# A retention prefix state computed in a stage of its own, or inside the normalisation loop

## The chip, the cores and the metric

The kernel runs on the 8 NeuronCores of one Trainium2 chip. Each core works alone on half a sequence: 4 batch entries times 2 halves of 2048 tokens. The metric is the device time of the slowest core in microseconds. TensorE is called PE here, VectorE DVE, ScalarE ACT, GpSimd POOL and SyncE SP. PE, DVE, ACT and POOL each work through their own instructions in program order and meet through semaphores; SP and POOL issue the DMA transfers.

## The reference

One layer of a decoder. With `h = RMSNorm(x)` and `z = h @ W_in` (9728 columns):

- retention (4 heads, key width 128, value width 256, chunks of 128 tokens) on the columns `rq, rk, rv, rg` of `z`. The keys are rotated by position and weighted by a decay; the running state of a head is `state = state * gamma^128 + sum over the chunk of (k * k_decay)^T v`, and each chunk's queries meet the state of the chunks before it
- dilated sliding-window attention in three head groups on `aq, ak, av`
- both branches gated and merged, `x + (...) @ W_o`; then an MLP with squared ReLU, then a gated per-layer embedding.

A core that owns the second half of a sequence needs, besides its own 2048 tokens, the first 2048 (`x_pre`): the attention windows reach back into them, and the retention state at the middle of the sequence is the decayed sum over their 16 chunks. This sum is the prefix state `R32`, 128 x 1024 in fp32 (4 heads of 128 x 256). Cores that own a first half are given zeros for `x_pre` and run the same program.

## The kernel before

`build_program` is one straight program without loops on the chip. `Sched` records, for every tile, who wrote and who read it last; `S.op` and `S.dma` put the semaphore waits that follow from this ahead of the instruction, on the engine that issues it. A DMA that writes a tile waits at its issue for the tile's last writer too, so several loads under one tracker (`Trk`) go one after the other, and the issuing engine stands still between them.

`pipeline(n, stages, skews)` writes out the software pipelines: at step s it calls the stages in reverse order of the list, each for tile s minus its skew. The order of the calls is the order of the instructions on every engine. Nothing reorders them later.

The stages, with their start in the profile:

1. **Norm stage** (L309 to L359, from 0 us). Three weight blocks for the attention (`wK`, `wV`, `wQ`, 1024 KB each as bf16) are requested on POOL. Then 32 tiles of 128 tokens, 16 of `x_pre` and 16 of `x_own`, go through `a_s0` (load by SP; sum of squares on ACT, L341; two small POOL instructions in `rstd_pool`, L230 and L233; scaling on DVE, L344) and, two steps later, `a_s1` (8 transposes on PE, L263; copy to `hT_pre` or `hT_own` on ACT, L355). The xt ring has 3 buffers. Then a barrier.
2. **Attention** (from 127 us), three groups of a key/value pipeline and a query pipeline each.
3. **Merge** (from 758 us). The retention weights `Wr` (3072 columns, 6 loads under one tracker on POOL) come in, while 16 tiles of attention results are merged.
4. **Prefix stage** (L658 to L753, from 873 us). `R32` is set to zero. Then 16 steps: `p0` multiplies the tile's `hT_pre` with the key columns and the two halves of the value columns of `Wr` (three groups of 8 matmuls, into the PSUM banks pz0, pz2 and ps0) and has SP load two position tables; `p1` copies the values to SBUF on ACT (L709, L710), rotates the keys in two DVE instructions that read PSUM (L676, L678) and two POOL instructions (L681, L713); `pu0` and `pu1` make two small matmuls each (L729) and add them to `R32` in two DVE instructions each (L736). A barrier follows, and the room of `hT_pre` is given up.
5. **Own retention stage** (from 1022 us): the same work and much more for the 16 own tiles, in a pipeline of 11 stages that starts from `R32` (L764).
6. **Gates, output projection, MLP, embedding** (from 1318 us), which the change doesn't touch.

The PSUM has 8 banks, one for each of pz0 to pz2, pt, ps0, ps1, po0 and po1. The norm stage uses pt and po1 for its transposes; the other six are free in it.

Before, `pipeline(NT, [pu1, p0, pu0, p1], [3, 0, 3, 1])` writes a prefix step in the order p1, pu0, p0, pu1.

Of the kernel before, what the change touches and what calls it, by code (L numbers as in the profile page):

```python
# [15 lines left out]
NT = 16  # L16
GAMMAS = [1.0 - 2.0 ** (-5.0 - h) for h in range(4)]
# [121 lines left out]
def swap_view(ap, nh):  # L139
    a = ap.ap  # L140
    return bass.AP(ap.tensor, ap.offset + 64, [list(a[0]), [128, nh], [-64, 2], [1, 64]])


def hv(ap, nh, w):
    return ap.rearrange("p (h w) -> p h w", h=nh, w=w)


def build_program(stop_after=None):
    nc = bass.Bass("TRN2", target_bir_lowering=False)
# [7 lines left out]
    w_in = din("w_in", [D, 9728])  # L157
# [14 lines left out]
    rcos = din("rcos", [4096, 128])  # L172
    rsin = din("rsin", [4096, 128])
# [3 lines left out]
    rtab = din("rtab", [128, 12])  # L177
# [13 lines left out]
    ges = ExitStack()  # L191
    with ges:
        S = Sched(nc, ges)
# [51 lines left out]
        hT_pre = mk_alloc(pes, "left")("hT_pre", [128, 8, TOK], BF16)  # L245

        def mm_group(out_ap, pairs, reads, out_trk):
            def fn():
                n = len(pairs)
                ins = None  # L250
                for i, (l, r) in enumerate(pairs):
                    ins = nc.tensor.matmul(out_ap, l, r, start=(i == 0), stop=(i == n - 1))  # L252
                return ins
            S.op(S.pe, fn, reads=reads, writes=[out_trk])
# [12 lines left out]
        def pipeline(n, stages, skews=None):  # L267
            skews = skews or list(range(len(stages)))
            for step in range(n + max(skews)):
                for f, sk in reversed(list(zip(stages, skews))):  # L270
                    i = step - sk
                    if 0 <= i < n:
                        f(i)
# [30 lines left out]
        def finish():  # L304
            S.barrier()
            for so in S.dsems:
                S.sp.h.wait_ge(so.sem, so.val)

        aes = ExitStack()  # L309
        ges.enter_context(aes)  # L310
        aa = mk_alloc(aes, "right")
        wK = aa("wK", [128, 8, 512], BF16)
        wV = aa("wV", [128, 8, 512], BF16)
        wQ = aa("wQ", [128, 8, 512], BF16)
        wK_t, wV_t, wQ_t = Trk("wK"), Trk("wV"), Trk("wQ")
        for dst_, dst_t_, col0_ in ((wK, wK_t, 4608 + 2 * 512), (wV, wV_t, 6144 + 2 * 512), (wQ, wQ_t, 3072 + 2 * 512)):
            S.dma(S.pool, dst_[:], w_in[:, col0_:col0_ + 512].rearrange("(c p) n -> p c n", p=128), dst_t_, writes=[dst_t_])
        with ExitStack() as es:
            ra = mk_alloc(es, "right")
            gmix_b = ra("gmix_b", [128, D], F32)  # L320
            gmix_t = Trk("gmix")
            S.dma(S.sp, gmix_b[:], bcast_rows(g_mix, D), gmix_t, writes=[gmix_t])
            tmp = {"ss": Ring(ra, "ss", [128, 1], F32, 2), "sd": Ring(ra, "sd", [128, 1], F32, 2),
                   "rs": Ring(ra, "rs", [128, 1], F32, 2), "xn": Ring(ra, "xn", [128, D], BF16, 2)}
            xt = Ring(ra, "xt", [128, D], F32, 3)
            tmp["xn"] = Ring(ra, "xn3", [128, D], BF16, 3)
            hpre_t = Trk("hpre")
            hown_t = Trk("hown")
            ctxA = {}

            def a_s0(t):
                src = x_pre if t < NT else x_own
                tt = t % NT
                xa, xa_t = xt.next()
                S.dma(S.sp, xa[:], src[tt * 128:(tt + 1) * 128, :], xa_t, writes=[xa_t])
                ss, ss_t = tmp["ss"].next()
                sd, sd_t = tmp["sd"].next()
                rs, rs_t = tmp["rs"].next()
                xn, xn_t = tmp["xn"].next()
                junk, junk_t = junkr.next()  # L340
                S.op(S.act, lambda: nc.scalar.activation(out=junk[:], in_=xa[:], func=AF.Square, accum_out=ss[:, 0:1]),  # L341
                     reads=[xa_t], writes=[ss_t, junk_t])
                rstd_pool(rs[:, 0:1], ss[:, 0:1], 1.0 / D, 1, ss_t, sd[:, 0:1], sd_t, rs_t)
                S.op(S.dve, lambda: nc.vector.scalar_tensor_tensor(out=xn[:], in0=xa[:], scalar=rs[:, 0:1], in1=gmix_b[:],  # L344
                                                                   op0=ALU.mult, op1=ALU.mult),
                     reads=[xa_t, rs_t, gmix_t], writes=[xn_t])
                ctxA[t] = (xn, xn_t)

            def a_s1(t):
                xn, xn_t = ctxA.pop(t)  # L350
                tt = t % NT
                k = t % 2
                transposes(xn[:], 8, xn_t, ptb[k], ptb_t[k])
                dstT = hT_pre if t < NT else hT_own
                S.op(S.act, lambda: nc.scalar.copy(out=dstT[:, :, tt * 128:(tt + 1) * 128],  # L355
                                                   in_=ptb[k].rearrange("p (c t) -> p c t", c=8)),
                     reads=[ptb_t[k]], writes=[hpre_t if t < NT else hown_t])
            pipeline(2 * NT, [a_s0, a_s1], [0, 2])
            S.barrier()  # L359
            if stop_after == "A":  # L360
                dbg_dump(hT_own[:].rearrange("p c t -> p (c t)"), 16384, True, ra)
                finish()
                return nc
# [285 lines left out]
        with ExitStack() as es:  # L649
# [5 lines left out]
            S.dma(S.sp, MT[:], mt_tab[:, :], rc_t, writes=[rc_t])  # L655
            S.dma(S.sp, rt[:], rtab[:, :], rc_t, writes=[rc_t])
            S.dma(S.sp, gn_b[:], bcast_rows(ret_gn, D), rc_t, writes=[rc_t])
            R32 = ra("R32", [128, 1024], F32)  # L658
            R32_t = Trk("R32")
            S.op(S.pool, lambda: nc.gpsimd.memset(R32[:], 0.0), writes=[R32_t])  # L660
            RD = 5
            rcr = Ring(ra, "rc", [128, 128], F32, 3)
            rsr = Ring(ra, "rs_", [128, 128], F32, 3)
# [22 lines left out]
            BS = (ps[1], ps_t[1])  # L686
# [52 lines left out]
                            reads=[bank[1], R32_t], writes=[R32_t])  # L739
                return r0, r1, upd  # L740

            p0, p1, pupd = mk_stages(hT_pre, False, 0)
            PB = (po[0], po_t[0])

            def pu0(t):
                pupd(t, 0, BS)

            def pu1(t):
                pupd(t, 1, PB)
                rx.pop((False, t))  # L750
            pipeline(NT, [pu1, p0, pu0, p1], [3, 0, 3, 1])
            S.barrier()
            pes.close()  # L753

            with ExitStack() as es3:
# [470 lines left out]
```

How the kernel before makes its waits and increments, by code:

```python
    def _wait(self, eng, deps):  # L80
        for so, v in deps.items():
            if so is eng.prog and eng is self.pe:
                continue
            if eng.seen.get(so, 0) >= v:
                continue
            eng.h.wait_ge(so.sem, v)
            eng.seen[so] = v
# [10 lines left out]
    def op(self, eng, fn, reads=(), writes=()):  # L98
        self._wait(eng, self._deps(reads, writes))
        ins = fn()
        eng.prog.val += 1
        ins.then_inc(eng.prog.sem, 1)
        self._mark((eng.prog, eng.prog.val), reads, writes)
# [1 line left out]
    def dma(self, eng, out, in_, owner, reads=(), writes=()):  # L105
        self._wait(eng, self._deps(reads, writes))
        if owner.dsem is None:
            owner.dsem = {}
        kind = "sw" if eng is self.pool else "hw"
        if kind not in owner.dsem:
            owner.dsem[kind] = self._sem("d", 16)
            self.dsems.append(owner.dsem[kind])
        so = owner.dsem[kind]
        ins = eng.h.dma_start(out=out, in_=in_)
        so.val += 16
        ins.then_inc(so.sem, 16)
        self._mark((so, so.val), reads, writes)
# [186 lines left out]
        def finish():  # L304
            S.barrier()
            for so in S.dsems:
                S.sp.h.wait_ge(so.sem, so.val)
```

## Time and profile before

| | us |
|---|---|
| median of 2 runs | 2427.59 (2407.18 and 2447.99) |
| profiled execution, its own time | 2405.54 |
| its span, first to last instruction, slowest core | 2404.5 |
| spans of the 8 cores | 2386.4 to 2404.5 |
| mean granted clock of TensorE, by core | 0.877 to 0.880 |
| PE busy | 1722.7 (72%) |
| DVE busy | 924.8 (38%) |
| ACT busy | 749.2 (31%) |
| POOL busy | 880.2 (37%) |

The busy times are sums over stages that have different limits, so they say little of any one of them; a matmul's time in the profile contains its passage through the array, so that matmuls overlap each other. In the timeline rows further down, "x16" means 16 instructions merged into one row, and the bracket tells how long the engine had been idle before and which engine's instruction ended that.

### The profile page before, as it was taken

The page shows a single profiled execution, that of the slowest core. Times are in us where ns is not written, and L with a number is a line of the kernel's source. Part 1 is how long each engine was busy: PE and PEld are TensorE (multiplying, and loading weights), DVE is VectorE, ACT ScalarE, POOL GpSimd, SP SyncE. Part 2 cuts the span into 40 slices and gives each one's busy share as a digit, 9 for nine tenths or more (in the row PEclk, how much of TensorE's full clock was granted, in tenths as well). Part 3 has the DMA queues.
Part 4 walks back from the last instruction along what each step waited for, and adds up shares of the span by engine and source line. Part 5 has one row for each costly group of instructions (what it writes and reads, how often), then busy time and mean ns, then how long its engine had stood idle before and what let it go on. Part 6 is the DMA issues. An engine that isn't in the chain of part 4 may idle for free.

```text
span 2404.5 us, 30739 instructions; the slowest of 8 cores (2386.4 to 2404.5 us)
## 1 busy us (share of the span) xinstructions
PE 1722.7 (72%) x8708; PEld 845.5 (35%) x8708; DVE 924.8 (38%) x1641; ACT 749.2 (31%) x2006; POOL 880.2 (37%) x974
## 2 busy tenths in 40 slices
PE   1389658767863047798776058887859999999977
PEld 1256434334332023244443023333423333333333
DVE  2445554554563123333333023333413333333354
ACT  4644563474472011123334112222321111111132
POOL 2256654664562442244333111111122322233255
PEclk9999978987985568899887578989989999999999
DMA  8511313313114840000000640000432522222023
GB/s 176 167 39 34 63 59 74 65 49 81 32 46 125 169 141 16 7 19 9 7 3 6 100 81 7 10 7 3 140 53 35 80 36 36 36 36 36 1 55 104
DMA packets 114118, 134.74 MB, mean 56 GB/s; under 512 B 8864, under 2 KB 88352, under 8 KB 113824
## 3 DMA queue, kind: packets, MB, share of 16 engines
q0 software_dynamic: 42608, 45.72, 12.6%
q1 hardware_dynamic: 71344, 87.07, 11.7%
q8 instruction: 73, 1.20, 0.2%
q14 instruction: 93, 0.76, 0.1%
HBM read 155.00 MB, written 23.46 MB: 74 GB/s over the span
## 4 chain that ended last, share of the span: by engine, by line
PE 56%; DVE 12%; issue 10%; DMA 9%; POOL 7%; ACT 5%; DVEq 1%; POOLq 0%; ACTq 0%; SPq 0%
PE pz L252 33%; PE ps L252 15%; DMA sb_Wr<-w_in 4%; DVE sb_x_all L1076 3%; PE pt L263 2%; POOL sb_tA L455 2%; DVE sb_tB L452 1%; PE po L252 1%; POOL sb_ot L1145 1%; DMA scr_att<-sb_ut 1%; PE po L263 1%; ACT sb_junk L860 1%; POOL sb_m L961 1%; DMA sb_mg<-scr_att 1%; DMA sb_xt<-x_pre 1%
## 5 line engine op out<-in xcount | busy, mean ns | idle before, releaser
L1076 DVE TENSOR_TENSOR sb_x_all<-ps,sb_x_all 128x512 f32<-128x512 f32 x256 | 177.0, 692 | 351.8 <-PE ps L252 341.7
L252 PE MATMUL ps<-sb_wdn,sb_aT 128*128 128x512 bf16 x1024 | 251.1, 388 | 35.8 <-POOL sb_aT L1069 19.1
L1069 POOL TENSOR_TENSOR sb_aT<-sb_rl 128x512 bf16<-128x512 f32 x128 | 132.9, 1038 | 314.4 <-ACT sb_rl L1068 314.4
L252 PE MATMUL pz<-sb_Wr,sb_hT_own 128*128 128x512 bf16 x896 | 244.0, 433 | 5.3 <-issue 2.4
L252 PE MATMUL pz<-sb_actT,sb_wu 128*128 128x512 bf16 x1024 | 225.1, 382 | 15.8 <-DMA sb_wu<-w_up 15.8
L455 POOL TENSOR_TENSOR sb_tA<-sb_tA,sb_tB 128x512 f32<-128x512 f32 x117 | 148.4, 1269 | 200.5 <-DVE sb_tB L452 200.5
L1068 ACT ACTIVATE sb_rl<-pz 128x512 f32<-128x512 f32 x128 | 76.6, 598 | 414.6 <-PE pz L252 407.7
L457 DVE TENSOR_TENSOR sb_qkf<-sb_tA,sb_rs 128x512 bf16<-128x512 f32 x117 | 92.8, 793 | 186.4 <-POOL sb_tA L455 184.5
L252 PEld LDWEIGHTS ps<-sb_wdn,sb_aT 128*128 128x128 bf16 x1024 | 91.2, 98 | 195.7 <-issue 135.2
L252 PEld LDWEIGHTS pz<-sb_actT,sb_wu 128*128 128x128 bf16 x1024 | 100.7, 98 | 138.8 <-issue 19.6
L429 ACT ACTIVATE sb_junk<-pz 128x128 bf16<-128x128 f32 x468 | 124.0, 287 | 65.4 <-PE pz L252 65.2
L252 PEld LDWEIGHTS pz<-sb_Wr,sb_hT_own 128*128 128x128 bf16 x896 | 96.9, 110 | 131.1 <-issue 59.2
L252 PE MATMUL pz<-sb_wQ,sb_hT_own 128*128 128x512 bf16 x384 | 109.2, 437 | 21.7 <-DVE sb_tB L452 21.7
L961 POOL TENSOR_TENSOR sb_m<-sb_m 128x512 bf16<-128x512 f32 x32 | 40.5, 1264 | 218.1 <-DVE sb_m L959 218.1
L429 ACT ACTIVATION_READ_ACCUMULATOR sb_junk<-pz 128x1 f32 x468 | 102.0, 218 | 0.0
L252 PE MATMUL pz<-sb_wK,sb_hT_own 128*128 128x512 bf16 x384 | 92.8, 385 | 10.1 <-DVE sb_tB L452 4.7
L252 PE MATMUL pz<-sb_Wr,sb_hT_pre 128*128 128x512 bf16 x256 | 75.4, 461 | 33.8 <-DVE sb_rtB L678 31.1
L681 POOL TENSOR_TENSOR sb_kf<-sb_rtA,sb_rtB 128x512 bf16<-128x512 f32 x32 | 40.6, 1269 | 149.5 <-DVE sb_rtB L678 149.1
L736 DVE SCALAR_TENSOR_TENSOR sb_R<-sb_R,ps 128x256 f32<-128x256 f32 x96 | 40.3, 420 | 129.6 <-PE ps L729 124.4
L953 ACT ACTIVATE sb_gr<-sb_t 128x512 f32<-128x512 f32 x64 | 40.3, 631 | 150.8 <-DVE sb_t L950 150.8
L950 DVE TENSOR_TENSOR sb_t<-pz,sb_bg_b 128x512 f32<-128x512 f32 x48 | 33.1, 692 | 127.0 <-PE pz L252 118.2
L230 POOL TENSOR_SCALAR sb_sd<-sb_ss 128x1 f32<-128x1 f32 x64 | 15.4, 241 | 176.6 <-ACT sb_junk L341 72.3
(186 smaller groups left out, 3176.4 us busy)
## 6 DMA issues: line engine op xcount, KB each, us to landing
sb_xt<-x_own SPq DMA_DIRECT2D x32, 512.0 KB, 3.9
scr_att<-sb_ut SPq DMA_DIRECT2D x48, 264.0 KB, 2.1
sb_mg<-scr_att SPq DMA_DIRECT2D x16, 792.0 KB, 6.4
sb_Wr<-w_in POOLq DMA_DIRECT2D x10, 1024.0 KB, 8.8
sb_xt<-x_pre SPq DMA_DIRECT2D x16, 512.0 KB, 7.6
sb_wu<-w_up POOLq DMA_DIRECT2D x8, 1024.0 KB, 9.2
sb_wdn<-w_down POOLq DMA_DIRECT2D x8, 1024.0 KB, 13.3
y<-sb_ot SPq DMA_DIRECT2D x16, 512.0 KB, 2.7
```

Source lines behind the costliest of these rows:

```text
L252: ins = nc.tensor.matmul(out_ap, l, r, start=(i == 0), stop=(i == n - 1))
L263: ins = nc.tensor.transpose(dst[:, off + k * 128:off + (k + 1) * 128], src_ap[:, k * 128:(k + 1) * 128], ident[:])
L429: ins = nc.scalar.activation(out=junk[:, h * 128:(h + 1) * 128], in_=z[:, h * 128:(h + 1) * 128], func=AF.Square, accum_out=ss4[:, h:h + 1])
L455: S.op(S.pool, lambda: nc.gpsimd.tensor_tensor(out=tA[:], in0=tA[:], in1=tB[:], op=ALU.add), reads=[tA_t, tB_t], writes=[tA_t])
L457: S.op(S.dve, lambda: nc.vector.tensor_tensor(out=hv(of[:], 4, 128), in0=hv(tA[:], 4, 128), in1=rs4[:].unsqueeze(2).to_broadcast([128, 4, ...
L681: S.op(S.pool, lambda: nc.gpsimd.tensor_tensor(out=of[:], in0=tA[:], in1=tB[:], op=ALU.add), reads=[tA_t, tB_t], writes=[of_t])
L736: S.op(S.dve, lambda: nc.vector.scalar_tensor_tensor(out=R32[:, h * 256:(h + 1) * 256], in0=R32[:, h * 256:(h + 1) * 256], scalar=gC, in1= ...
L953: S.op(S.act, lambda: nc.scalar.activation(out=gr[:], in_=t0[:], func=AF.Sigmoid), reads=[t0_t], writes=[gr_t])
L961: S.op(S.pool, lambda: nc.gpsimd.tensor_tensor(out=m[:, c0:c0 + 512], in0=m1[:], in1=m2[:], op=ALU.add), reads=[m1_t, m2_t], writes=[m_t])
L1068: S.op(S.act, lambda: nc.scalar.activation(out=r1[:], in_=pz[bank][:], func=AF.Relu), reads=[pz_t[bank]], writes=[r1_t])
L1069: S.op(S.pool, lambda: nc.gpsimd.tensor_tensor(out=aT[:, j, tg * 512:(tg + 1) * 512], in0=r1[:], in1=r1[:], op=ALU.mult), reads=[r1_t], wr ...
L1076: S.op(S.dve, lambda: nc.vector.tensor_tensor(out=x1_all[:, t, c0:c0 + 512], in0=ps[hf][:], in1=x1_all[:, t, c0:c0 + 512], op=ALU.add), re ...
```

## The change

The prefix stage goes, with its barrier. Its work is written into the norm stage's pipeline: `pp0` is the former `p0` on a weight tile `WrKV` of its own (1536 columns in three loads under one tracker, requested on POOL ahead of `wK`, `wV` and `wQ`), `pp1` the former `p1`, `ppu` the former `pu0` and `pu1`. The matmuls, DVE, ACT and POOL instructions of a tile are the same in number, shape and operands, and the banks are the same. `R32` is now allocated and set to zero on POOL ahead of the weight loads. `Wr` is still loaded whole in the merge stage, since the own retention stage uses its 3072 columns.

The new pipeline writes each step s in this order: `pp1` for tile s-5, `ppu(.,0)` for s-7, `pp0` for s-4, `ppu(.,1)` for s-7, `a_s1` for s-2, `a_s0` for s. The four new stages run only for the 16 tiles of `x_pre`, so `pp0` is there in steps 4 to 19, and steps 23 to 33 are as before.

```diff
--- before.py
+++ after.py
@@ -306,6 +306,11 @@
             for so in S.dsems:
                 S.sp.h.wait_ge(so.sem, so.val)
 
+        res = ExitStack()
+        ges.enter_context(res)
+        R32 = mk_alloc(res, "right")("R32", [128, 1024], F32)
+        R32_t = Trk("R32")
+        S.op(S.pool, lambda: nc.gpsimd.memset(R32[:], 0.0), writes=[R32_t])
         aes = ExitStack()
         ges.enter_context(aes)
         aa = mk_alloc(aes, "right")
@@ -313,8 +318,6 @@
         wV = aa("wV", [128, 8, 512], BF16)
         wQ = aa("wQ", [128, 8, 512], BF16)
         wK_t, wV_t, wQ_t = Trk("wK"), Trk("wV"), Trk("wQ")
-        for dst_, dst_t_, col0_ in ((wK, wK_t, 4608 + 2 * 512), (wV, wV_t, 6144 + 2 * 512), (wQ, wQ_t, 3072 + 2 * 512)):
-            S.dma(S.pool, dst_[:], w_in[:, col0_:col0_ + 512].rearrange("(c p) n -> p c n", p=128), dst_t_, writes=[dst_t_])
         with ExitStack() as es:
             ra = mk_alloc(es, "right")
             gmix_b = ra("gmix_b", [128, D], F32)
@@ -324,6 +327,88 @@
                    "rs": Ring(ra, "rs", [128, 1], F32, 2), "xn": Ring(ra, "xn", [128, D], BF16, 2)}
             xt = Ring(ra, "xt", [128, D], F32, 3)
             tmp["xn"] = Ring(ra, "xn3", [128, D], BF16, 3)
+            WrKV = ra("WrKV", [128, 8, 1536], BF16)
+            WrKV_t = Trk("WrKV")
+            for k in range(3):
+                S.dma(S.pool, WrKV[:, :, k * 512:(k + 1) * 512],
+                      w_in[:, 512 + k * 512:512 + (k + 1) * 512].rearrange("(c p) n -> p c n", p=128), WrKV_t, writes=[WrKV_t])
+            for dst_, dst_t_, col0_ in ((wK, wK_t, 4608 + 2 * 512), (wV, wV_t, 6144 + 2 * 512), (wQ, wQ_t, 3072 + 2 * 512)):
+                S.dma(S.pool, dst_[:], w_in[:, col0_:col0_ + 512].rearrange("(c p) n -> p c n", p=128), dst_t_, writes=[dst_t_])
+            prt = ra("prt", [128, 12], F32)
+            prt_t = Trk("prt")
+            S.dma(S.sp, prt[:], rtab[:, :], prt_t, writes=[prt_t])
+            prc = Ring(ra, "prc", [128, 128], F32, 3)
+            prs = Ring(ra, "prs", [128, 128], F32, 3)
+            ptA = Ring(ra, "ptA", [128, 512], F32, 2)
+            ptB = Ring(ra, "ptB", [128, 512], F32, 2)
+            pkf = Ring(ra, "pkf", [128, 512], BF16, 3)
+            pkd = Ring(ra, "pkd", [128, 512], BF16, 3)
+            pvr = Ring(ra, "pv", [128, 1024], BF16, 5)
+            PBK, PBV0, PBV1 = (pz[0], pz_t[0]), (pz[2], pz_t[2]), (ps[0], ps_t[0])
+            PKV = [(ps[1], ps_t[1]), (po[0], po_t[0])]
+            px = {}
+
+            def pp0(t):
+                rc, rc_tk = prc.next()
+                rs_, rs_tk = prs.next()
+                S.dma(S.sp, rc[:], rcos[t * 128:(t + 1) * 128, :], rc_tk, writes=[rc_tk])
+                S.dma(S.sp, rs_[:], rsin[t * 128:(t + 1) * 128, :], rs_tk, writes=[rs_tk])
+                for bk, c0 in ((PBK, 0), (PBV0, 512), (PBV1, 1024)):
+                    mm_group(bk[0][:], [(hT_pre[:, c, t * 128:(t + 1) * 128], WrKV[:, c, c0:c0 + 512]) for c in range(8)],
+                             [WrKV_t, hpre_t], bk[1])
+                px[t] = dict(tab=(rc, rc_tk, rs_, rs_tk))
+
+            def pp1(t):
+                X = px[t]
+                rc, rc_tk, rs_, rs_tk = X["tab"]
+                v, v_t = pvr.next()
+                S.op(S.act, lambda: nc.scalar.copy(out=v[:, 0:512], in_=PBV0[0][:]), reads=[PBV0[1]], writes=[v_t])
+                S.op(S.act, lambda: nc.scalar.copy(out=v[:, 512:1024], in_=PBV1[0][:]), reads=[PBV1[1]], writes=[v_t])
+                tA, tA_t = ptA.next()
+                tB, tB_t = ptB.next()
+                kf, kf_t = pkf.next()
+                kd, kd_t = pkd.next()
+                z = PBK[0]
+                cb = rc[:].unsqueeze(1).to_broadcast([128, 4, 128])
+                sb_ = rs_[:].rearrange("p (a f) -> p a f", a=2).unsqueeze(1).to_broadcast([128, 4, 2, 64])
+                S.op(S.dve, lambda: nc.vector.tensor_tensor(out=hv(tA[:], 4, 128), in0=hv(z[:], 4, 128), in1=cb, op=ALU.mult),
+                     reads=[PBK[1], rc_tk], writes=[tA_t])
+                S.op(S.dve, lambda: nc.vector.tensor_tensor(out=tB[:].rearrange("p (h a f) -> p h a f", h=4, a=2),
+                                                            in0=swap_view(z[:], 4), in1=sb_, op=ALU.mult),
+                     reads=[PBK[1], rs_tk], writes=[tB_t])
+                S.op(S.pool, lambda: nc.gpsimd.tensor_tensor(out=kf[:], in0=tA[:], in1=tB[:], op=ALU.add),
+                     reads=[tA_t, tB_t], writes=[kf_t])
+                S.op(S.pool, lambda: nc.gpsimd.tensor_tensor(out=hv(kd[:], 4, 128), in0=hv(kf[:], 4, 128),
+                                                             in1=prt[:, 0:4].unsqueeze(2).to_broadcast([128, 4, 128]), op=ALU.mult),
+                     reads=[kf_t, prt_t], writes=[kd_t])
+                X.update(v=(v, v_t), kd=(kd, kd_t))
+
+            def ppu(t, pr):
+                X = px[t]
+                kd, kd_t = X["kd"]
+                v, v_t = X["v"]
+                bank = PKV[pr]
+
+                def kvmm():
+                    ins = None
+                    for hh in range(2):
+                        h = 2 * pr + hh
+                        ins = nc.tensor.matmul(bank[0][:, hh * 256:(hh + 1) * 256], kd[:, h * 128:(h + 1) * 128],
+                                               v[:, h * 256:(h + 1) * 256], start=True, stop=True)
+                    return ins
+                S.op(S.pe, kvmm, reads=[kd_t, v_t], writes=[bank[1]])
+                for hh in range(2):
+                    h = 2 * pr + hh
+                    gC = float(GAMMAS[h] ** 128)
+                    S.op(S.dve, lambda: nc.vector.scalar_tensor_tensor(
+                        out=R32[:, h * 256:(h + 1) * 256], in0=R32[:, h * 256:(h + 1) * 256], scalar=gC,
+                        in1=bank[0][:, hh * 256:(hh + 1) * 256], op0=ALU.mult, op1=ALU.add),
+                        reads=[bank[1], R32_t], writes=[R32_t])
+                if pr == 1:
+                    px.pop(t)
+
+            def pre_only(f, *a):
+                return lambda t: f(t, *a) if t < NT else None
             hpre_t = Trk("hpre")
             hown_t = Trk("hown")
             ctxA = {}
@@ -355,7 +440,7 @@
                 S.op(S.act, lambda: nc.scalar.copy(out=dstT[:, :, tt * 128:(tt + 1) * 128],
                                                    in_=ptb[k].rearrange("p (c t) -> p c t", c=8)),
                      reads=[ptb_t[k]], writes=[hpre_t if t < NT else hown_t])
-            pipeline(2 * NT, [a_s0, a_s1], [0, 2])
+            pipeline(2 * NT, [a_s0, a_s1, pre_only(ppu, 1), pre_only(pp0), pre_only(ppu, 0), pre_only(pp1)], [0, 2, 7, 4, 7, 5])
             S.barrier()
             if stop_after == "A":
                 dbg_dump(hT_own[:].rearrange("p c t -> p (c t)"), 16384, True, ra)
@@ -655,9 +740,6 @@
             S.dma(S.sp, MT[:], mt_tab[:, :], rc_t, writes=[rc_t])
             S.dma(S.sp, rt[:], rtab[:, :], rc_t, writes=[rc_t])
             S.dma(S.sp, gn_b[:], bcast_rows(ret_gn, D), rc_t, writes=[rc_t])
-            R32 = ra("R32", [128, 1024], F32)
-            R32_t = Trk("R32")
-            S.op(S.pool, lambda: nc.gpsimd.memset(R32[:], 0.0), writes=[R32_t])
             RD = 5
             rcr = Ring(ra, "rc", [128, 128], F32, 3)
             rsr = Ring(ra, "rs_", [128, 128], F32, 3)
@@ -739,17 +821,6 @@
                             reads=[bank[1], R32_t], writes=[R32_t])
                 return r0, r1, upd
 
-            p0, p1, pupd = mk_stages(hT_pre, False, 0)
-            PB = (po[0], po_t[0])
-
-            def pu0(t):
-                pupd(t, 0, BS)
-
-            def pu1(t):
-                pupd(t, 1, PB)
-                rx.pop((False, t))
-            pipeline(NT, [pu1, p0, pu0, p1], [3, 0, 3, 1])
-            S.barrier()
             pes.close()
 
             with ExitStack() as es3:
```

## Rows read from the trace of the kernel before

**Rows 1.** The page: shares of the chain that ended last, by engine.

```profile
PE 56%; DVE 12%; issue 10%; DMA 9%; POOL 7%; ACT 5%; DVEq 1%; POOLq 0%; ACTq 0%; SPq 0%
```

**Rows 2.** Windows, prefix stage: window, length, busy time by engine, clock, DMA.

```profile
873.30:1022.20 148.90, 111.33 (x448) 46.85 (x448) 45.29 (x96) 18.78 (x32) 38.24 (x34) 0.86 0.07 20
```

**Rows 3.** Timeline, a prefix step: start, length, engine, operation [idle before <-what ended it].

```profile
942.61 3.61 PE L252 MATMUL pz<-sb_Wr,sb_hT_pre 128*128 128x512 bf16 x16 [2.25 <-DVE sb_rtB L678]
...
946.32 0.59 ACT L709 CAST sb_v<-pz 128x512 bf16<-128x512 f32 x1 [5.66 <-PE pz L252]
...
947.79 0.38 PE L729 MATMUL po<-sb_v,sb_kd 128*128 128x256 bf16 x2
...
948.34 0.94 DVE L736 SCALAR_TENSOR_TENSOR sb_R<-sb_R,po 128x256 f32<-128x256 f32 x2 [5.03 <-PE po L729]
949.21 0.68 DVE L676 TENSOR_TENSOR sb_rtA<-pz,sb_rc 128x512 f32<-128x512 f32 x1
...
950.63 5.30 PE L252 MATMUL pz<-sb_Wr,sb_hT_pre 128*128 128x512 bf16 x16 [2.25 <-DVE sb_rtB L678]
```

**Rows 4.** Timeline, first instructions of the prefix stage, and its end.

```profile
873.30 0.95 POOL L660 MEMSET sb_R<- 128x1024 f32 x1 [4.66 <-DMA scr_o<-sb_oTt]
873.32 4.89 PE L252 MATMUL pz<-sb_Wr,sb_hT_pre 128*128 128x512 bf16 x16 [2.70 <-DMA scr_o<-sb_oTt]
...
883.82 6.45 PE L252 MATMUL pz<-sb_Wr,sb_hT_pre 128*128 128x512 bf16 x16 [3.88 <-DVE sb_rtB L678]
...
1007.22 3.61 PE L252 MATMUL pz<-sb_Wr,sb_hT_pre 128*128 128x512 bf16 x16 [2.25 <-DVE sb_rtB L678]
...
1022.24 7.24 PE L252 MATMUL pz<-sb_Wr,sb_hT_own 128*128 128x512 bf16 x24 [2.41 <-issue]
...
1031.05 5.34 PE L252 MATMUL pz<-sb_Wr,sb_hT_own 128*128 128x512 bf16 x24
```

**Rows 5.** Timeline, norm stage: the transposes of one tile and what follows.

```profile
81.67 1.01 PE L263 MATMUL po<-sb_ident,sb_xn 128*128 128x128 bf16 x8 [2.20 <-ACT sb_junk L341]
...
112.20 1.01 PE L263 MATMUL po<-sb_ident,sb_xn 128*128 128x128 bf16 x8 [2.17 <-DVE sb_xn L344]
...
113.36 1.01 ACT L355 COPY sb_hT_own<-po 128x1024 bf16<-128x1024 bf16 x1 [1.12 <-PE po L263]
114.26 1.06 ACT L341 ACTIVATE sb_junk<-sb_xt 128x1024 bf16<-128x1024 f32 x1
...
116.77 1.28 DVE L344 SCALAR_TENSOR_TENSOR sb_xn<-sb_xt,sb_rs,sb_gmix_b 128x1024 bf16<-128x1024 f32 x1 [1.90 <-POOL sb_rs L233]
```

**Rows 6.** Timeline of PE, two bursts that begin after a pause.

```profile
518.49 0.27 PE L575 MATMUL ps<-sb_vaug,sb_P 128*128 128x129 bf16 x1 [4.80 <-DVE sb_ut L585]
...
520.68 3.62 PE L252 MATMUL pz<-sb_wQ,sb_hT_own 128*128 128x512 bf16 x8
...
525.36 1.89 PE L252 MATMUL pz<-sb_wQ,sb_hT_own 128*128 128x512 bf16 x8
...
1441.97 0.61 PE L263 MATMUL pt<-sb_ident,sb_m 128*128 128x128 bf16 x8 [2.66 <-POOL sb_m L961]
1442.42 5.30 PE L252 MATMUL pz<-sb_Wr,sb_hT_own 128*128 128x512 bf16 x16
```

**Rows 7.** Timeline of the start: weight loads' issue and the first tiles.

```profile
15.58 0.91 POOL L114 DMA_DIRECT2D sb_wK<-w_in  x1 [0.36 <-issue]
...
17.35 0.89 POOL L114 DMA_DIRECT2D sb_wQ<-w_in  x1
18.32 0.19 POOL L230 TENSOR_SCALAR sb_sd<-sb_ss 128x1 f32<-128x1 f32 x1
...
23.99 1.00 ACT L355 COPY sb_hT_pre<-po 128x1024 bf16<-128x1024 bf16 x1
```

**Rows 8.** Timeline of POOL: one of six serial weight loads.

```profile
796.37 0.87 POOL L114 DMA_DIRECT2D sb_Wr<-w_in  x1 [7.86 <-DMA sb_Wr<-w_in]
```

**Rows 9.** DMA view, first 145 us: issue, count, KB each, us to landing.

```profile
sb_wK<-w_in POOLq DMA_DIRECT2D x1, 1024.0 KB, 15.5
```

## The prediction

> **What bounds the kernel now.** I read the chain of waits first. PE makes up 56% of it [rows 1], and in the two stretches that matter the causes differ, so each is read by itself. The windows view gives the prefix stage 148.9 us, with PE busy 111.3 of them, DVE 45.3, ACT 18.8, POOL 38.2, at a granted clock of 0.86 [rows 2]. Its timeline shows a step in which PE makes 24 matmuls of 512 columns and then idles 2.25 us: the DVE update of `R32` (0.94) waits for the last of them, the two rotation instructions stand behind it, and the next step's first group waits for the second of those, as it frees pz0 [rows 3]. A step is 8.02 us (942.61 to 950.63). In some steps part of the matmuls runs at 1.2 GHz instead of 2.4: 16 of them then take 5.30 instead of 3.61 us.
>
> The norm stage is bound by nobody's work, but by a relay. From a tile's transposes the way leads over the ACT copy to the square sum that stands behind it, over POOL to the DVE scaling, 4.57 us from 112.20 to 116.77 [rows 5]. The transposes of that step don't depend on it, only those two steps later, so steps follow each other every 3.05 us (81.67 to 112.20 are ten) and PE idles 2.2 of them [rows 5]. Into this idle time the change writes 24 matmuls per tile.
>
> **What is saved.** From the first matmul of the prefix stage to that of the own stage 873.32 to 1022.24 = 148.9 us go [rows 4]. The own stage then begins on the spot at which the prefix stage began, and inherits its first wait: DVE's rotation had to wait for constants and position tables, and the second step's matmuls began 10.5 us after the first (873.32 to 883.82), against 8.8 in the own stage (1022.24 to 1031.05), whose tables were early. That is 1.7 us back. **Saved: 147.2 us.** The loads of `Wr` stay, and stay hidden by the merge: the fourth of the six goes out at 796.37 in turns of 8.73 us [rows 8], so the last lands near 822, and the merge ends at 873 [rows 4]. The moved instructions are the same in number, so their busy time is no gain; the gain can only come from lying beside something.
>
> **What a step of the new loop costs.** I follow the orders written by the pipeline. PE: (updates), 24 matmuls, 2 small ones, 8 transposes. ACT: value copies, copy to `hT_pre`, square sum. POOL: two rotation instructions, two for the norm. DVE: **rotation of tile s-5, four updates, scaling of tile s; then the next step's rotation**. In program order this closes a ring: the rotation of the next step frees pz0 and stands behind the scaling on DVE; the scaling needs the square sum of this step; this stands on ACT behind the copy of the transposes; and the transposes stand on PE behind the 24 matmuls. Nothing in it overlaps. The relay that the norm stage hid by two steps of skew is now waited for once a step. Piece by piece, from the first of 24 matmuls:
> - to the small pair 942.61 to 947.79 = 5.18 at full clock, and 0.22 for two matmuls of 256 columns (half the 0.216 us of one of 512, twice): **5.40** [rows 3]
> - transposes to scaling: 4.57 [rows 5], less 0.40, as 8 transposes take 0.61 rather than 1.01 behind matmuls at the full clock [rows 5, 6]: **4.17**
> - scaling to rotation on DVE: 1.28 of the instruction, less the 0.07 by which a follower starts early (948.34 + 0.94 against 949.21): **1.21** [rows 3, 5]
> - rotation to PE: 949.21 to 950.63 = **1.42** [rows 3].
>
> Together 12.20 us at full clock, with PE idle for about 6.1 of them. What that pause costs in clock no row shows for this pattern. Below: nothing, as in the step from 942.61, behind a pause of 2.25 [rows 3]. The gate stage loses 5.30 - 3.61 = 1.69 in each of its steps, behind 2.66 of idle and transposes [rows 3, 6]; prefix steps mostly lose the same. Behind 3.88 idle one step took 6.45, a loss of 2.84 [rows 4]. In the attention, behind 4.80 idle, everything from 518.49 ran at the lower level for 5.8 us, which loses 2.9 (the 8 matmuls at 520.68 take 3.62, those at 525.36 1.89) [rows 6]. I take **1.9**: the gate steps are the repeated case of a dense burst begun by transposes or full-width matmuls, and the longer pause pulls upward. The ends, 0 and 2.9, are kept. A step is then **14.1 us**.
>
> What lies beside it at no cost: the two value copies (0.59 each, behind the square sum, 3 us ahead of the group that needs the bank) [rows 3]; the updates, which end before the scaling can start; POOL's two rotation instructions, early in the step. The tables' loads go ahead of the x load in SP's queue and wait for a rotation two steps back, so x is issued two steps, 28 us, before its use; that covers even slow landings. If this cover were gone, it would be the landing less 28 us.
>
> **The start.** `WrKV` comes in three loads under one tracker, so POOL stands still for two of them, and the norm of the first tile, on POOL too, waits. `R32`'s zeroing moves the first issue from 15.58 to 16.5 (0.95) [rows 4, 7]; two turns of 0.87 + 7.86 [rows 8] bring the third to 34.0; it and the three attention weights take four issues of 0.89, and the first norm runs at 37.6 instead of 18.32, that is 19.3 us late [rows 7]. `pp0` of step 4 needs the copy of tile 1, which ended at 24.99 and now at 44.3, and the third load, landed at about 42.5. It starts at **44.5**. A first load as slow as the 15.5 us of `wK` [rows 9] would make this 51. The Trainium skill, DMA: Bandwidth & Descriptors, Anatomy of one DMA, fits a load as 2.0 us plus bytes over 436 GB/s; as an estimate that is 4.4 us for 1024 KB, and the sum would be 8.7 us lower by it. The measured turn of 8.73 disagrees and decides.
>
> **The sum.** Step 19's matmuls start at 44.5 + 15 x 14.1 = 256.0, its transposes 7.3 later at 263.3. Before, these transposes (tile 17) started at 81.67 [rows 5]: 181.6 us later. What follows is as before, but for the draining of the last tiles in steps 20 to 22: 1.2 for two value copies and some 1.8 for updates that no longer hide in steps of 3.05, 3.0 in all. Against **184.6 added** stand 147.2 saved: **+37.4 us**. On the profiled execution's 2405.5 this gives **2443 us**, 1.6% more. The median shown, 2427.6, is of two runs 41 us apart, the lower of which (2407) fits the profiled one; I work from that level.
>
> **The rivals.**
> - *The clock stays low for longer* (slower, 2459). Place: the first matmuls of every step. The 2.9 us of the attention instead of 1.9 make a step 15.1: +16. It ends above 2% if the loss exceeds 2.6 us a step. For it: the pauses most like the new one in length (3.88 and 4.80) lost 2.84 and 2.9. Against: those bursts open with small matmuls or at a stage's start, and the gate steps, all 16 alike, lose 1.69. Its extreme is a burst wholly at 1.2 GHz: 3.9 more than my step, 2505. Chances 0.27 and 0.04.
> - *The stages overlap as intended* (faster, 2346). If the relay hid behind the matmuls, a step would cost what a prefix step costs at full clock, 8.02: 16 x 6.1 = 97 less. The Trainium skill, Perfetto Trace Analysis, Optimization Strategy, says that stretches with different most-contended engines may gain from being interleaved. Here it would need DVE to rotate before it scales, and the written order forbids it; DVE has 45 busy us in this work, so capacity is not the question. The change breaks even at 11.8 us a step. Chance 0.07.
> - *The clock never falls*, 12.2 a step: 2412. A pause of 6 us is against it. Chance 0.05.
> - *The own stage can't start earlier*, since `Wr` or the merge holds it: then nothing would be saved. The loads were over by about 822 us, 50 before the stage could begin, so I leave it under 0.02.
>
> **How the numbers follow.** My forecast, a serial loop of 13.6 to 14.9 us, has 0.57; its own range is 2435 to 2456. About 2% (48 us) is what a measurement of this kernel can tell from no change. Slower by more: the first rival with both its parts, 0.31, and 0.04 of my own case's upper edge with the slow first load: 0.35. Faster by more: 0.05 of the overlap. Within: 0.60. The range goes from 2412, the loop at full clock, to 2475: 2459, with 7 for the slow load and 9 for the other ends.
>
> **What would show it.** In the changed profile: steps of about 14 us in the norm stage; PE's first group of each step released by the rotation, and DVE's scaling by POOL; PE idle 6 us a step; the first group of 512-column matmuls at 44 to 51 us; the attention starting at about 312 us instead of 128; the own stage's first matmul where the prefix stage's was, relative to the merge's end. I am wrong if steps take under 12 us (the ring isn't closed), if the clock row shows full speed, or if the loads take the first 60 us. The step that I trust least is the loss in clock.

## The result, and the profile after

The changed kernel takes 2444.9 us (median of 11 runs) against 2408.9 for the kernel before (median of 10 on the same chips). The ratio is **1.0159, with a 95% interval of 1.0139 to 1.0180**. A few executions of every kernel were disturbed and took longer (up to 2624 us): the medians given here and below hold all runs, the ratios only the undisturbed ones. The forecast was 2443 us, +1.6%, within 2% of no change, and that is where it is: a small loss, clear of noise.

The profiled execution has a span of 2439.0 us, 34.5 more than before; the forecast was 37.4. The windows view cuts the new norm stage where its 24-matmul groups begin and where the last of them is nearly done (columns: window, its length, busy time with count of PE, weight loads, DVE, ACT and POOL, granted clock, DMA share, GB/s):

```profile
0.00:52.30 52.30, 2.02 (x16) 1.58 (x17) 3.85 (x3) 6.43 (x9) 11.37 (x22) 1.00 0.66 111
52.30:263.00 210.70, 121.92 (x537) 54.20 (x548) 58.39 (x96) 47.94 (x77) 46.37 (x62) 0.76 0.29 71
263.00:316.60 53.60, 18.61 (x143) 13.27 (x143) 23.45 (x29) 29.64 (x43) 13.40 (x31) 0.58 0.33 99
```

In 210.7 us PE has 122 busy, DVE 58, ACT 48, POOL 46. No engine is full; the prefix stage alone had 75% for PE [rows 2]. The granted clock is 0.76 against 0.86. The timeline of one step tells why (start, length, engine, operation, idle before and what ended it):

```profile
203.20 5.32 PE L252 MATMUL pz<-sb_WrKV,sb_hT_pre 128*128 128x512 bf16 x15 [5.72 <-DVE sb_ptB L376]
...
208.36 1.89 PE L252 MATMUL ps<-sb_WrKV,sb_hT_pre 128*128 128x512 bf16 x8
...
210.08 0.38 PE L396 MATMUL po<-sb_pv,sb_pkd 128*128 128x256 bf16 x2
...
210.30 0.61 PE L263 MATMUL po<-sb_ident,sb_xn 128*128 128x128 bf16 x8
...
211.00 1.01 ACT L440 COPY sb_hT_pre<-po 128x1024 bf16<-128x1024 bf16 x1 [10.45 <-PE po L263]
211.91 1.06 ACT L426 ACTIVATE sb_junk<-sb_xt 128x1024 bf16<-128x1024 f32 x1
...
213.22 0.19 POOL L230 TENSOR_SCALAR sb_sd<-sb_ss 128x1 f32<-128x1 f32 x1 [7.52 <-ACT sb_junk L426]
213.56 0.55 POOL L233 TENSOR_TENSOR sb_rs<-sb_sd,sb_nhalf 128x1 f32<-128x1 f32 x1
...
214.22 1.29 DVE L429 SCALAR_TENSOR_TENSOR sb_xn<-sb_xt,sb_rs,sb_gmix_b 128x1024 bf16<-128x1024 f32 x1 [2.63 <-POOL sb_rs L233]
215.42 0.68 DVE L374 TENSOR_TENSOR sb_ptA<-pz,sb_prc 128x512 f32<-128x512 f32 x1
216.03 0.68 DVE L376 TENSOR_TENSOR sb_ptB<-pz,sb_prs 128x512 f32<-128x512 f32 x1
```

It is the ring of the prediction, in one column: matmuls, transposes, copy, square sum, two POOL instructions, scaling, and only then the rotation of the next step (L374, L376), which stands behind the scaling. ACT's copy waited 10.45 us for the transposes, and DVE's scaling 2.63 for POOL. PE next starts at 216.85. These are three of PE's first groups, seen alone:

```profile
80.06 5.45 PE L252 MATMUL pz<-sb_WrKV,sb_hT_pre 128*128 128x512 bf16 x16 [6.07 <-DVE sb_ptB L376]
...
216.85 5.32 PE L252 MATMUL pz<-sb_WrKV,sb_hT_pre 128*128 128x512 bf16 x16 [5.72 <-DVE sb_ptB L376]
...
257.81 5.32 PE L252 MATMUL pz<-sb_WrKV,sb_hT_pre 128*128 128x512 bf16 x16 [5.72 <-DVE sb_ptB L376]
```

PE is released by the second rotation instruction after 5.72 us of idling, and 16 matmuls take 5.32 us where 3.61 is the full clock [rows 3]. 13 steps from 80.06 to 257.81 are 13.67 us each.

The start, in POOL's timeline:

```profile
16.24 0.91 POOL L114 DMA_DIRECT2D sb_WrKV<-w_in  x1
28.24 0.88 POOL L114 DMA_DIRECT2D sb_WrKV<-w_in  x1 [11.09 <-DMA sb_WrKV<-w_in]
39.64 0.87 POOL L114 DMA_DIRECT2D sb_WrKV<-w_in  x1 [10.52 <-DMA sb_WrKV<-w_in]
...
43.21 0.19 POOL L230 TENSOR_SCALAR sb_sd<-sb_ss 128x1 f32<-128x1 f32 x1
```

and in PE's, first the stage's first 512-column matmuls, then the attention's:

```profile
52.30 5.67 PE L252 MATMUL pz<-sb_WrKV,sb_hT_pre 128*128 128x512 bf16 x16 [3.78 <-DMA sb_WrKV<-w_in]
```

```profile
316.61 3.02 PE L252 MATMUL pz<-sb_wK,sb_hT_pre 128*128 128x512 bf16 x7 [3.50 <-POOL sb_ut L476]
```

The own retention stage, where the separate prefix stage used to begin:

```profile
1057.76 6.25 PE L252 MATMUL pz<-sb_Wr,sb_hT_own 128*128 128x512 bf16 x23 [3.05 <-DMA scr_o<-sb_oTt]
...
1067.56 5.34 PE L252 MATMUL pz<-sb_Wr,sb_hT_own 128*128 128x512 bf16 x23 [1.83 <-DVE sb_rtB L760]
```

In the kernel before, the attention started here:

```profile
127.76 3.60 PE L252 MATMUL pz<-sb_wK,sb_hT_pre 128*128 128x512 bf16 x8 [2.26 <-issue]
```

The bookkeeping by these marks, against [rows 4]: the norm stage ends 188.9 us later; attention and merge take 741.1 instead of 745.6 (-4.4); the prefix stage's 148.9 are gone; from the own stage on 1381.2 instead of 1382.3 (-1.0). The sum is +34.5. The two small terms can't be called an effect of the change: over the kernels below, whose instructions there are the same, these stretches vary between 741 and 746, and between 1379 and 1396 us.

### The profile page after: what moved, and what is told of

Same layout as the page of the kernel before. It is cut to its first block, busy times and chain, and to the rows that moved or that the text cites. A ratio compares the mean times of both kernels' runs of the same rounds, so it can differ in the third digit from the quotient of the medians.

```text
span 2439.0 us, 30450 instructions; the slowest of 8 cores (2424.6 to 2439.0 us)
## 1 busy us (share of the span) xinstructions
PE 1704.4 (70%) x8557; PEld 842.7 (35%) x8708; DVE 924.0 (38%) x1641; ACT 744.7 (31%) x2006; POOL 882.0 (36%) x977
## 3 DMA queue, kind: packets, MB, share of 16 engines
q1 hardware_dynamic: 71488, 87.07, 11.4%
## 4 chain that ended last, share of the span: by engine, by line
PE 55%; DVE 11%; issue 10%; DMA 10%; POOL 7%; ACT 5%; DVEq 1%; SPq 0%; POOLq 0%; ACTq 0%
PE pz L252 33%; PE ps L252 15%; DMA sb_Wr<-w_in 4%; DVE sb_x_all L1147 3%; PE pt L263 2%; DMA sb_WrKV<-w_in 1%; POOL sb_tA L540 1%; DVE sb_tB L537 1%; PE po L252 1%; POOL sb_ot L1216 1%; PE po L263 1%; ACT sb_junk L426 1%; ACT sb_junk L931 1%; POOL sb_m L1032 1%; POOL sb_rs L233 1%
## 5 line engine op out<-in xcount | busy, mean ns | idle before, releaser
L252 PE MATMUL pz<-sb_Wr,sb_hT_own 128*128 128x512 bf16 x870 | 237.9, 431 | 11.9 <-issue 5.5
L252 PE MATMUL pz<-sb_actT,sb_wu 128*128 128x512 bf16 x1004 | 222.7, 381 | 16.6 <-DMA sb_wu<-w_up 15.5
L252 PE MATMUL pz<-sb_WrKV,sb_hT_pre 128*128 128x512 bf16 x247 | 84.0, 510 | 92.5 <-DVE sb_ptB L376 63.9
L429 DVE SCALAR_TENSOR_TENSOR sb_xn<-sb_xt,sb_rs,sb_gmix_b 128x1024 bf16<-128x1024 f32 x32 | 41.1, 1284 | 134.3 <-POOL sb_rs L233 128.8
L252 PEld LDWEIGHTS pz<-sb_WrKV,sb_hT_pre 128*128 128x128 bf16 x256 | 30.6, 124 | 142.3 <-issue 131.6
```

## Experiments

The theory: **the loss is made by the written order**, which closes a ring through all four engines. Rivals: a false wait, since `hT_pre` has one tracker for all tiles; PE and its clock as the bound; DMA at the start. Ratios are to the kernel before. The diffs shorten `pre_only(ppu, 1)` to `ppu1` and so on; a step writes the stages of the list from the last to the first.

### The scaling a step later

```diff
-pipeline(2*NT, [a_s0, a_s1, ppu1, pp0, ppu0, pp1], [0, 2, 7, 4, 7, 5])
+pipeline(2*NT, [a_s0, a_s1, ppu1, pp0, a_x, ppu0, pp1], [0, 2, 7, 4, 1, 7, 5])   # a_x: the DVE scaling, taken out of a_s0
```

> The changed kernel with one DVE instruction per tile moved: the scaling of tile s is written one step later, behind the rotation and the first updates of that step. Ring theory (the next rotation stands behind the scaling, which stands behind the transposes and the 24 matmuls): the ring is open, PE's first group then waits only for the rotation as in the old prefix stage (8.0 us) plus up to 1.7 us of half clock, so a step falls from 13.67 to 8 to 10 us, the norm stage ends 60 to 90 us earlier, and the kernel takes 2355 to 2385. Rival 'the shared tracker of hT_pre is the wait' (a group of matmuls waits for the ACT copy of a later tile, which waits for the transposes): a step stays above 12 us and the time above 2420. Rival 'PE is the bound, through its clock': little changes, 2430 to 2445.

Ratio 0.9809 (0.9779 to 0.9838); profiled span 2358.1, 80.9 less than the changed kernel. Its timeline:

```profile
133.59 3.61 PE L252 MATMUL pz<-sb_WrKV,sb_hT_pre 128*128 128x512 bf16 x16 [1.80 <-DVE sb_ptB L376]
...
134.73 1.27 POOL L379 TENSOR_TENSOR sb_pkf<-sb_ptA,sb_ptB 128x512 bf16<-128x512 f32 x1
134.88 2.20 DVE L435 SCALAR_TENSOR_TENSOR sb_xn<-sb_xt,sb_rs,sb_gmix_b 128x1024 bf16<-128x1024 f32 x1 [0.58 <-POOL sb_rs L233]
136.20 1.77 POOL L381 TENSOR_TENSOR sb_pkd<-sb_pkf,sb_prt 128x512 bf16<-128x512 bf16 x1 [0.20 <-POOL sb_pkf L379]
...
141.61 3.61 PE L252 MATMUL pz<-sb_WrKV,sb_hT_pre 128*128 128x512 bf16 x16 [1.80 <-DVE sb_ptB L376]
```

A step is 8.02 us, exactly that of the old prefix stage at full clock, and PE idles 1.80 instead of 5.72. One instruction per tile, moved, is worth 3.4% of the kernel, and turns the loss into a gain. The ring is shown, and the clock came back by itself: no group of 16 takes longer than 3.61 us once the steps are steady.

### The norm ahead of the matmuls

```diff
-[a_s0, a_s1, ppu1, pp0, ppu0, pp1], [0, 2, 7, 4, 7, 5]
+[ppu1, pp0, a_s0, a_s1, ppu0, pp1], [7, 4, 0, 2, 7, 5]
```

> The changed kernel with the order inside a step altered, nothing else: the transposes, the copy and the whole norm of tile s are written ahead of the 24 matmuls instead of behind them. Ring theory: the transposes no longer stand behind the matmuls, so the norm runs beside them; but the first group now waits for the copy just written, through the shared tracker of hT_pre, behind two value copies on ACT (0.6 + 0.6 + 1.0 us). A step of 8.5 to 11 us, time 2360 to 2400. Tracker rival: this is the worst order for it, no gain, 2430 or more.

Ratio 0.9812 (0.9790 to 0.9834), span 2352.9; the step came out shorter than the 8.5 to 11 us expected.

```profile
128.90 3.61 PE L252 MATMUL pz<-sb_WrKV,sb_hT_pre 128*128 128x512 bf16 x16 [1.80 <-DVE sb_ptB L376]
...
136.93 3.61 PE L252 MATMUL pz<-sb_WrKV,sb_hT_pre 128*128 128x512 bf16 x16 [1.80 <-DVE sb_ptB L376]
```

Cut at another place, the ring opens to the same step of 8.02 us. The wait for the copy by the shared tracker shows only in the first steps; later the rotation is the last to come.

### One tracker per tile

```diff
-hpre_t = Trk("hpre")
+hpre_ts = [Trk("hpre%d" % i) for i in range(NT)]   # pp0(t) reads tile t's, a_s1 writes its own
```

> The changed kernel with one tracker per tile of hT_pre instead of one for all, same order. Ring theory: the copy ends 5 us ahead of the rotation on which the matmuls wait, so nothing changes: step 13.7 us, time within 3 us of the changed kernel's 2445. Tracker rival: a step shortens by a microsecond or more, 2425 or less.

Ratio 1.0189 (1.0167 to 1.0212), against the changed kernel's 1.0159 (1.0139 to 1.0180). No gain, as the intervals overlap.

```profile
231.68 5.32 PE L252 MATMUL pz<-sb_WrKV,sb_hT_pre 128*128 128x512 bf16 x16 [5.72 <-DVE sb_ptB L376]
...
245.33 5.32 PE L252 MATMUL pz<-sb_WrKV,sb_hT_pre 128*128 128x512 bf16 x16 [5.72 <-DVE sb_ptB L376]
```

The step stays at 13.65 us. The false wait exists and costs nothing.

### The pause filled

```diff
-pipeline(2*NT, [a_s0, a_s1, ppu1, pp0, ppu0, pp1], [0, 2, 7, 4, 7, 5])
+pipeline(2*NT, [a_s0, fill, a_s1, ppu1, pp0, ppu0, pp1], [0, 4, 2, 7, 4, 7, 5])
+def fill(t):   # 24 matmuls of 512 columns into pz1, read by nobody, behind the transposes
+    for i in range(24): nc.tensor.matmul(pz[1][:], WrKV[:, 0, 0:128], WrKV[:, 1, 0:512], start=True, stop=True)
```

> The changed kernel with 24 matmuls of 512 columns more per step, written behind the transposes into the PSUM bank pz1 that nobody reads (5.2 us at full clock in a pause of 5.7 us). Clock theory (the pause costs 1.7 us a step at half clock): the 16 steps take about 12.0 us instead of 13.67, and the time falls by 20 to 27 us to 2418 to 2425 although PE does 384 matmuls more. If the matmuls at 5.3 us for 16 have another cause, or if a pause of under 1 us is enough to lose the clock: the same time or up to 10 us more.

Ratio 1.0081 (1.0057 to 1.0105); span 2416.4, 22.6 less than the changed kernel, with 384 matmuls more.

```profile
221.70 3.61 PE L252 MATMUL pz<-sb_WrKV,sb_hT_pre 128*128 128x512 bf16 x16 [0.54 <-DVE sb_ptB L376]
225.15 1.89 PE L252 MATMUL ps<-sb_WrKV,sb_hT_pre 128*128 128x512 bf16 x8
226.87 0.38 PE L396 MATMUL po<-sb_pv,sb_pkd 128*128 128x256 bf16 x2
227.09 0.61 PE L263 MATMUL pt<-sb_ident,sb_xn 128*128 128x128 bf16 x8
227.54 5.34 PE L448 MATMUL pz<-sb_WrKV 128*128 128x512 bf16 x24
232.72 0.38 PE L396 MATMUL ps<-sb_pv,sb_pkd 128*128 128x256 bf16 x2
233.64 3.61 PE L252 MATMUL pz<-sb_WrKV,sb_hT_pre 128*128 128x512 bf16 x16 [0.54 <-DVE sb_ptB L376]
```

The added work (227.54) leaves a pause of 0.54 ahead of the next group, and this takes 3.61 us again. A step is 11.94 us, 1.7 less. So the pause costs about 1.7 us a step through the half clock behind it, and the ring's own time at full clock is near the 12.2 us that the prediction summed.

### Three trackers for the three loads

```diff
-WrKV_t = Trk("WrKV")
+WrKV_ts = [Trk("WrKV%d" % k) for k in range(3)]   # each group of matmuls waits for its own third
```

> The changed kernel with a tracker for each of the three loads of WrKV, so that POOL issues all six weight loads in a row and the first norm follows at about 22 us instead of 43. If the start is set by the standing still of POOL, the first 512-column matmuls begin well before 52 us and the time falls by 8 to 15 us. If it is set by the landing of 3 MB of weights (my view: the last WrKV load lands at 45 to 50 us either way, now beside the x loads), they begin at 48 to 51 us and the time falls by 1 to 5 us, to 2440 to 2444.

Ratio 1.0157 (1.0131 to 1.0183): not to be told from the changed kernel. In PE's timeline:

```profile
28.29 3.33 PE L252 MATMUL pz<-sb_WrKV,sb_hT_pre 128*128 128x512 bf16 x8 [1.51 <-ACT sb_hT_pre L440]
...
39.64 3.57 PE L252 MATMUL pz<-sb_WrKV,sb_hT_pre 128*128 128x512 bf16 x8 [8.02 <-DMA sb_WrKV<-w_in]
51.35 3.57 PE L252 MATMUL ps<-sb_WrKV,sb_hT_pre 128*128 128x512 bf16 x8 [8.14 <-DMA sb_WrKV<-w_in]
```

The key group starts at 28.3, well ahead of the 48 to 51 us expected, and the first value group at 39.6, but the last value group waits till 51.35 for its weights, a microsecond before the whole lot had landed with one tracker. For the step as a whole the landing of the weights sets the start, not POOL's standing still. The attention began 4.7 us earlier than in the changed kernel (311.9); in the total this can't be seen.

### Without the prefix work

```diff
-pipeline(2*NT, [a_s0, a_s1, ppu1, pp0, ppu0, pp1], [0, 2, 7, 4, 7, 5])
+pipeline(2*NT, [a_s0, a_s1], [0, 2])
```

> The changed kernel without the prefix work: the four prefix stages aren't called, the loads stay, and R32 stays zero (the output lacks the prefix state). It measures what was saved and what the loads ahead of the norm cost, apart from the loop. By the sum: the norm stage ends at 127.8 + 24.9 = about 153 us instead of 316.6, the rest is unchanged, so 2445 - 164 = 2281 us, within 6. If the removal of the separate stage had side effects (the own stage starting slower, the merge held up), it would be 2295 or more.

It takes 2284.7 us, ratio 0.9503 (0.9474 to 0.9533), within the 6 us; span 2283.7.

```profile
151.79 3.19 PE L252 MATMUL pz<-sb_wK,sb_hT_pre 128*128 128x512 bf16 x7 [2.88 <-POOL sb_ut L476]
```

The loads ahead of the norm cost 24.0 us by themselves (151.8 against 127.8), and the loop, in the changed kernel, another 164.8. The saved stage was 148.9. With these loads ahead of the norm, the fusion gains only if its prefix work adds less than 125 us to the stage.

### Both updates first

```diff
-[a_s0, a_s1, ppu1, pp0, ppu0, pp1], [0, 2, 7, 4, 7, 5]
+[pp0, a_s0, a_s1, ppu1, ppu0, pp1], [4, 0, 2, 7, 7, 5]   # and one tracker per tile of hT_pre
```

> Both rings opened. Order inside a step: rotation and value copies, both updates, transposes and norm, then the 24 matmuls; one tracker per tile of hT_pre. With the norm written first alone a step is 8.02 us, of which PE idles 1.8 for the rotation that stands behind the update that stands behind the last matmuls. If that small ring is the bound, it goes too, and PE's own work remains (5.2 + 0.4 + 0.5 us): a step of 6.1 to 6.6 us and 2359 - 16 x 1.4 to 1.9 = 2329 to 2337 us. If an update written a little earlier only moves the wait (PE then waits for DVE's four updates, or ACT for the value copies): a step of 7.5 to 8, 2350 to 2360.

Ratio 0.9709 (0.9663 to 0.9755), span 2339.9.

```profile
116.16 3.40 PE L252 MATMUL pz<-sb_WrKV,sb_hT_pre 128*128 128x512 bf16 x15 [0.22 <-DVE sb_R L403]
...
122.18 3.61 PE L252 MATMUL pz<-sb_WrKV,sb_hT_pre 128*128 128x512 bf16 x15
...
128.41 3.61 PE L252 MATMUL pz<-sb_WrKV,sb_hT_pre 128*128 128x512 bf16 x16
...
134.86 3.40 PE L252 MATMUL pz<-sb_WrKV,sb_hT_pre 128*128 128x512 bf16 x15 [0.23 <-DVE sb_R L403]
```

Three steps are 18.70 us, 6.23 each, of which PE idles at most 0.23 (less, as the groups with x15 lack a record). Now PE bounds the loop: the rotation no longer stands behind an update that waits for the last matmuls. The edit changed two things at once, the order and the trackers, and no run parts them in this loop.

### The same, with a later start

```diff
-[pp0, a_s0, a_s1, ppu1, ppu0, pp1], [4, 0, 2, 7, 7, 5]
+[pp0, a_s0, a_s1, ppu1, ppu0, pp1], [10, 0, 2, 13, 13, 11]   # and a tracker for each load of WrKV
```

> As the kernel with the updates first, and besides: a tracker for each load of WrKV, and the prefix stages six steps later (the matmuls of tile t in step t+10 instead of t+4), so that the first ten tiles are normalised while the weights land. The matmuls begin at about 50 us, 16 steps of 6.1 to 6.6 us follow, and 8 plain steps of 3.05: the norm stage ends at 175 to 190 us instead of 317, 2300 to 2318 us. If the x loads beside six weight loads are what bounds the first ten tiles (they landed in 9 us each at the start), the matmuls begin at 65 to 75 us instead: 2320 to 2335.

Ratio 0.9669 (0.9629 to 0.9709), span 2316.3: the fastest of all that compute the prefix state. The four runs behind the ratio took 2317.3 to 2327.9 us, up to 10 above the 2300 to 2318 expected.

```profile
55.63 5.91 PE L252 MATMUL pz<-sb_WrKV,sb_hT_pre 128*128 128x512 bf16 x16
...
104.89 3.61 PE L252 MATMUL pz<-sb_WrKV,sb_hT_pre 128*128 128x512 bf16 x16
...
111.12 3.61 PE L252 MATMUL pz<-sb_WrKV,sb_hT_pre 128*128 128x512 bf16 x16
...
187.59 3.61 PE L252 MATMUL pz<-sb_wK,sb_hT_pre 128*128 128x512 bf16 x8 [3.09 <-POOL sb_ut L476]
```

The loop is the expected one, 6.23 a step, and the norm stage ends at 187.6, near the upper end of the expectation. The matmuls start at 55.6, between the two theories. ACT waited 14.7 us in all for x tiles, whose loads run beside six weight loads; this is the likely cause, which no run isolates. The rest of the miss lies behind the norm stage, in the stretches that vary between kernels.

### The kernel before, its own small ring opened

```diff
-pipeline(NT, [pu1, p0, pu0, p1], [3, 0, 3, 1])
+pipeline(NT, [p0, pu1, pu0, p1], [0, 3, 3, 1])
```

> The kernel before, its separate prefix stage kept, with one line altered: inside a prefix step both updates are written ahead of the 24 matmuls. It tells how much of the gain of the reordered fused kernels comes from the order and how much from lying beside the norm. If the small ring (rotation behind the update behind the last matmuls) costs what the fused kernels showed, a prefix step falls from 8.0 to 9.7 us (8.93 on average) to 5.6 to 6.2, the stage shrinks by 44 to 53 us and the kernel takes 2352 to 2362; the fused kernel with the late start (2326) then keeps 26 to 36 us for the fusion alone. If the clock or DVE holds the stage, it gains under 20 us: 2385 or more.

Ratio 0.9808 (0.9784 to 0.9832), median 2355.5, span 2350.8.

```profile
869.23 5.12 PE L252 MATMUL pz<-sb_Wr,sb_hT_pre 128*128 128x512 bf16 x16 [2.70 <-DMA scr_o<-sb_oTt]
...
925.36 3.62 PE L252 MATMUL pz<-sb_Wr,sb_hT_pre 128*128 128x512 bf16 x16
...
930.98 3.62 PE L252 MATMUL pz<-sb_Wr,sb_hT_pre 128*128 128x512 bf16 x16
...
971.88 6.72 PE L252 MATMUL pz<-sb_Wr,sb_hT_own 128*128 128x512 bf16 x24 [2.26 <-DVE sb_R L736]
```

A prefix step is 5.62 us, and the own stage begins 102.7 us after the prefix stage (869.23 to 971.88) instead of 148.9. So the order alone, without the fusion, is worth more than half of the best fused kernel's gain. What lying beside the norm brings is 0.9669 to 0.9808, 1.4% or some 34 us (1.0% for the one without the late start).

## Why the prediction was right, point by point

- **The ring.** Forecast from the written order; shown by two different cuts through it, each of which took the step from 13.67 to 8.02 us, and by the timeline.
- **The step**, 14.1 forecast, 13.67 measured. Matmuls to transposes 7.10 (203.20 to 210.30) against 5.40 + 1.9; transposes to scaling 3.92 against 4.17; scaling to rotation 1.20 against 1.21; rotation to PE 1.43 against 1.42. The clock's loss, the term trusted least, was 1.70, as in the gate steps [rows 6], and not the 1.9 taken or the 2.9 of the attention. So the first rival, a clock that stays low for longer, fell, and so did the clock that never falls. The filled pause shows that the pause makes the loss: without it all 16 matmuls ran at the full clock. The gate steps were a less even row than "all 16 alike": behind such a pause 14 groups took 5.30, and the one at 1427.07, behind 2.48 of idle, 3.62.
- **The start**, 44.5 forecast, 52.3 measured: this term was mis-sized by 7.8 us. I priced a turn of POOL at the 8.73 us of `Wr` [rows 8]; here the turns were 12.0 and 11.4 (16.24, 28.24, 39.64), so the first norm began 24.9 us late and not 19.3, and PE still waited for the third load. Both turns lay between the two rows that I had, 8.73 and 15.5 [rows 8, 9], and I took the low one for each. The start fell just outside the 44 to 51 us that I gave as its sign. By the Trainium skill, DMA: Bandwidth & Descriptors, Anatomy of one DMA, such a load would take 4.4 us, as an estimate; the turns of 11 to 12 us disagree.
- **Steps 4 to 19 together**: 7.8 later in the start, 6.0 less in fifteen steps; the last step's transposes began at 264.9 against 263.3. Two errors nearly cancelled, which was luck.
- **The drain**, 3.0 us forecast over the old course: 316.6 - 264.9 = 51.7 against 46.1 before, so 5.6. PE waited for DVE's updates of the last tiles.
- **The saved stage**: 147.2 forecast with a charge of 1.7 for the position tables. The second step of the own stage began 9.8 us after the first instead of 8.8 (1057.76, 1067.56), so 1.0 of it is there, too small to be seen in the total. The last rival fell too: the own stage's first matmul came 3.05 us behind PE's last work of the merge, as the prefix stage's had come 2.70 behind it.
- **The total**, +37.4 forecast and +34.5 measured: the norm stage ended 188.9 us later instead of 184.6, and the 4.4 us that attention and merge took less, which nothing in the forecast covers, hid this. That the total came so near is in part luck.
- **The overlap rival** (2346) described not this kernel but its neighbours. With the ring cut, the fused kernels took 0.9809 and 0.9812. The Trainium skill, Perfetto Trace Analysis, Optimization Strategy, says that interleaving stretches with different most-contended engines may gain: by the late start against the reordered separate stage, 0.9669 to 0.9808, the trace agrees, once the order lets the two run side by side.
- **Point of break-even**, forecast at 11.8 us a step: the filled kernel has 11.94 and is at 1.0081, so the true point lies lower, as the start and the drain cost 10 us more than I gave them.

## What to carry to other kernels

Before two pipelines are merged, write down for each engine the order of one step and follow it through to the next step: if the last instruction of one pipeline waits for the matmuls of the same step, and the first instruction of the next step stands behind it, the two run one after the other however idle the engines are. A wait belongs where its producer is already a step old, and moving a single instruction can be worth more than the fusion. And compare a fused stage with the separate one after giving both the best order: here an untouched neighbour of the change, one line in the old loop, was worth 1.9%.

## What the runs showed of the hardware beyond that

DVE and POOL slowed each other. With the scaling moved, it runs beside POOL's rotation, and takes 2.20 us instead of 1.28; the POOL instruction behind it takes 1.77 instead of 1.04 (134.88 and 136.20 in the first experiment's rows; all 9 of that stretch alike, 2.196 to 2.202 and 1.774 to 1.777). The first ends about 1.1 us after the POOL instruction it met, the second about 0.9 us after DVE's end, as if each had waited for the other to finish. The Trainium skill, SBUF — State Buffer, section SBUF: two separate sides, says that the two engines share a pair of ports, and that against a POOL operation that reads SBUF a DVE operation with two SBUF inputs blocks or is blocked for the whole instruction. The trace agrees. It cost nothing here: in the second experiment the two don't meet, take 1.29 and 1.04 us, and the step is 8.02 us all the same.

PE's clock: pauses of 5.72 us cost 1.70 us in every step, pauses of 1.80 (two kernels) and 0.54 cost nothing, and in the old prefix stage 2.25 us lay between, with a loss behind 7 of 11 of them.
